# A routing block with a PSUM prefix over tiles, packed rank and overflow, and the first gathers moved into it

## The edit

The totals of the tiles are no longer copied to SBUF and added up by VectorE. The total per expert is summed in PSUM over eight matmuls, and the prefix over the earlier tiles is accumulated on top of the prefix within a tile by seven more matmuls. Counts of 64 are taken by a rounding division (three instructions) in place of comparisons with a list of thresholds. An expert's overflow offset, times 4,096, is added to the rank, so that one masked sum gives both, and they are split again. The row numbers in the table are laid out as choice * 1024 + token in place of 2 * token + choice, so that the gather index comes by a subtraction; the readers of the stored rows follow. The instructions for the overflow table (`nov`, `ce`, `cf`, `eov`) stand behind the gather index. GpSimd, in the same block, clears the gather buffers (VectorE did it in the expert block), and issues the gathers of the first two pairs as soon as the index is there. The gather buffers are allocated at the other end of SBUF.

```diff
@@ routing block, VectorE
+                def floor(out, x, scratch, scale, shift):
+                    then(nc.vector.tensor_scalar(scratch, x, scale, shift - 0.5, ALU.mult, ALU.add))
+                    then(nc.vector.tensor_scalar(scratch, scratch, ROUND, None, ALU.add))
+                    then(nc.vector.tensor_scalar(out, scratch, -ROUND, 0.0, ALU.add, ALU.max))
+
+                dve.wait_ge(s_rp, 1)
+                floor(nex[:], ps_tot[:, 0:NE], nxa[:], 1.0 / C, -0.5 / C)
+                then(nc.vector.tensor_tensor_scan(cum[:], one64[:], nex[:], 0.0, ALU.mult, ALU.add))
+                tt(ovs[:], cum[:], nex[:], ALU.subtract)
                 dve.wait_ge(s_rp, 2)
-                then(nc.vector.tensor_copy(tot[:], ps_tot[:]))
-                for t in range(NT):
-                    tt(pre[:, t + 1, :], pre[:, t, :], tot[:, t, :], ALU.add)
-                tt(rt[:], ps_pre[:], pre[:, 0:NT, :], ALU.add)
+                then(nc.vector.scalar_tensor_tensor(rt[:], ovs[:].unsqueeze(1).to_broadcast([P, NT, NE]), PACK, ps_pre[:], ALU.mult, ALU.add))
                 for k in range(2):
                     tt(w4[:, :, k, :], oh[:, :, k, :], rt[:], ALU.mult)
-                red(t2["rank"][:], w4[:], ALU.add)
-                rank = t2["rank"][:].rearrange("p t k -> p (t k)")
-                tt(cm[:], rank.unsqueeze(2).to_broadcast([P, 2 * NT, MX]), thr[:].unsqueeze(1).to_broadcast([P, 2 * NT, MX]), ALU.is_ge)
-                red(t2["m"][:].rearrange("p t k -> p (t k)"), cm[:], ALU.add)
+                red(t2["pk"][:], w4[:], ALU.add)
+                floor(t2["ovk"][:], t2["pk"][:], t2["a"][:], 1.0 / PACK, 0.5 / PACK)
+                then(nc.vector.scalar_tensor_tensor(t2["rank"][:], t2["ovk"][:], -PACK, t2["pk"][:], ALU.mult, ALU.add))
+                floor(t2["m"][:], t2["rank"][:], t2["a"][:], 1.0 / C, 0.5 / C)
                 then(nc.vector.scalar_tensor_tensor(t2["slot"][:], t2["m"][:], -float(C), t2["rank"][:], ALU.mult, ALU.add))
-
-                wide = [P, NE, MX]
-                tt(cn[:], pre[:, NT, :].unsqueeze(2).to_broadcast(wide), thr[:].unsqueeze(1).to_broadcast(wide), ALU.is_gt)
-                red(nex[:], cn[:], ALU.add)
-                then(nc.vector.tensor_tensor_scan(cum[:], one64[:], nex[:], 0.0, ALU.mult, ALU.add))
-                tt(ovs[:], cum[:], nex[:], ALU.subtract)
-                for k in range(2):
-                    tt(w4[:, :, k, :], oh[:, :, k, :], ovs[:].unsqueeze(1).to_broadcast([P, NT, NE]), ALU.mult)
-                red(t2["ovk"][:], w4[:], ALU.add)
...
+                dve.wait_ge(s_rp, 3)
+                tab = ps_tab[:, 0:NIP]
+                then(nc.vector.tensor_scalar(ta[:], tab, 0.5, 4.0 * T, ALU.is_lt, ALU.mult))
+                then(nc.vector.scalar_tensor_tensor(te[:], ta[:], -1.0, tab, ALU.add, ALU.add))
+                then(nc.vector.tensor_scalar(tg[:], te[:], T - 0.5, -float(T), ALU.is_ge, ALU.mult))
+                tt(gidx[:], tg[:], te[:], ALU.add, "gidx")
+                then(nc.vector.tensor_copy(sidx[:], te[:]))
                 then(nc.vector.tensor_copy(nov[:], cum[0:1, NE - 1:NE]))
                 wo_ = [1, NOV, NE]
                 tt(ce[:], iN[0:1, 0:NOV].unsqueeze(2).to_broadcast(wo_), cum[0:1, :].unsqueeze(1).to_broadcast(wo_), ALU.is_ge)
                 red(cf[:], ce[:], ALU.add)
                 then(nc.vector.tensor_scalar(eov[:], cf[:], float(NE - 1), None, ALU.min))
 
-                dve.wait_ge(s_rp, 3)
-                then(nc.vector.tensor_copy(tb[:], ps_tab[:, 0:NIP]))
-                then(nc.vector.tensor_scalar(te[:], tb[:], 0.5, 4.0 * T, ALU.is_lt, ALU.mult))
-                tt(te[:], te[:], tb[:], ALU.add)
-                then(nc.vector.tensor_scalar(te[:], te[:], -1.0, None, ALU.add))
-                then(nc.vector.tensor_copy(sidx[:], te[:]))
-                then(nc.vector.tensor_scalar(te[:], te[:], 0.5, -0.25, ALU.mult, ALU.add))
-                then(nc.vector.tensor_scalar(te[:], te[:], ROUND, None, ALU.add))
-                then(nc.vector.tensor_scalar(te[:], te[:], -ROUND, None, ALU.add))
-                then(nc.vector.tensor_copy(gidx[:], te[:]))
@@ routing block, GpSimd, behind its constants
+                for t in (xg[0], xg[1], xg_x):
+                    nc.gpsimd.memset(t[:], 0.0).then_inc(s_clear, 1)
+                pool.wait_ge(s_clear, NS + 1)
+                pool.wait_ge(s_rv, at["gidx"])
+                for k in range(NS):
+                    nc.gpsimd.tensor_copy(gi[k][:], gidx[:, k:k + 1]).then_inc(s_idx, 1)
+                for k in range(NS):
+                    pool.wait_ge(s_idx, k + 1)
+                    gather(xg[k][:], s_gat[k], gi[k][:, 0:1])
@@ routing block, TensorE
-                nc.tensor.matmul(ps_pre[:].rearrange("p t e -> p (t e)"), stri[:], flat, start=True, stop=True).then_inc(s_rp, 1)
-                nc.tensor.matmul(ps_tot[:].rearrange("p t e -> p (t e)"), on16[:], flat, start=True, stop=True).then_inc(s_rp, 1)
+                for t in range(NT):
+                    last = nc.tensor.matmul(ps_tot[:, 0:NE], on16[:], ohs[:, t, :], start=t == 0, stop=t == NT - 1)
+                last.then_inc(s_rp, 1)
+                earlier = ps_pre[:].rearrange("p t e -> p (t e)")
+                nc.tensor.matmul(earlier, stri[:], flat, start=True, stop=False)
+                for t in range(1, NT):
+                    last = nc.tensor.matmul(earlier[:, NE * t:], on16[:], flat[:, :NE * (NT - t)], start=False, stop=t == NT - 1)
+                last.then_inc(s_rp, 1)
@@ expert block
-                for k in range(NS):
-                    pool.wait_ge(s_clear, k + 1)
-                    fetch_tokens(k, slice(k, k + 1), k + 1)
...
-                pool.wait_ge(s_clear, NS + 1)
                 over_tokens(0)
...
-                for t in (xg[0], xg[1], xg_x):
-                    nc.vector.memset(t[:], 0.0).then_inc(s_clear, 1)
```

More of the change, by code:

```diff
@@ L19 @@
 ROUND = 8388608.0
+PACK = 4096.0
 class Steps:
@@ L1571, in hybrid_block_kernel, with at_edge, gather @@
         s_dn = [sem(f"s_dn{k}") for k in range(NS)]
+        edge = ExitStack()
+        def at_edge(name, shape, dt=F32):
+            return edge.enter_context(nc.sbuf_tensor(name, shape, dt, side="right"))
+        xg = [at_edge(f"xg{k}", [P, D]) for k in range(NS)]
+        xg_x = at_edge("xg_x", [C, D])
+        gi = [at_edge(f"gi{k}", [P, 1], I32) for k in range(NS)]
+        s_idx, s_clear = sem("s_idx"), sem("s_clear")
+        s_gat = [sem(f"s_gat{k}") for k in range(NS)]
+        def gather(to, count, index):
+            nc.gpsimd.indirect_dma_start(to, None, xn_rows, bass.IndirectOffsetOnAxis(index, 0),
+                                         bounds_check=T - 1, oob_is_err=False).then_inc(count, 16)
         wring = ExitStack()
@@ L1589, in hybrid_block_kernel @@
             iN = sb("iN", [P, NIP], ctx=c6)
-            thr = sb("thr", [P, MX], ctx=c6)
             val = sb("val", [P, NT, 2], ctx=c6)
@@ L1595, in hybrid_block_kernel @@
             t1 = {n: sb("r1_" + n, [P, NT, 1], ctx=c6) for n in ("gm", "gs", "gw", "gi", "m1", "i1", "m2", "i2", "ex", "dn", "rc")}
-            t2 = {n: sb("r2_" + n, [P, NT, 2], ctx=c6) for n in ("ev", "rank", "m", "slot", "ovk", "a", "b", "c", "up", "ep", "pair", "mp", "mn")}
+            t2 = {n: sb("r2_" + n, [P, NT, 2], ctx=c6) for n in ("ev", "rank", "m", "slot", "ovk", "pk", "a", "b", "c", "up", "ep", "pair", "mp", "mn")}
             big = sb("r_big", [P, NT, NG, 8], ctx=c6)
@@ L1599, in hybrid_block_kernel @@
             ohs = sb("r_ohs", [P, NT, NE], BF16, c6)
-            tot = sb("r_tot", [P, NT, NE], ctx=c6)
-            pre = sb("r_pre", [P, NT + 1, NE], ctx=c6)
             rt = sb("r_rt", [P, NT, NE], ctx=c6)
             w4 = sb("r_w4", [P, NT, 2, NE], ctx=c6)
-            cm = sb("r_cm", [P, 2 * NT, MX], ctx=c6)
-            cn = sb("r_cn", [P, NE, MX], ctx=c6)
-            nex, cum, ovs, one64 = (sb("r_" + n, [P, NE], ctx=c6) for n in ("nex", "cum", "ovs", "one64"))
+            nxa, nex, cum, ovs, one64 = (sb("r_" + n, [P, NE], ctx=c6) for n in ("nxa", "nex", "cum", "ovs", "one64"))
             itf = sb("r_itf", [P, 2 * NT, NIP], ctx=c6)
@@ L1609, in hybrid_block_kernel @@
             sl16 = sb("r_sl16", [P, 2 * NT, P], F16, c6)
-            tb, te = (sb("r_" + n, [P, NIP], ctx=c6) for n in ("tb", "te"))
-            ce = sb("r_ce", [1, NOV, NE], ctx=c6)
+            ta, te, tg = (sb("r_" + n, [P, NIP], ctx=c6) for n in ("ta", "te", "tg"))
+            ce = sb("r_ce", [1, NOV, NE], BF16, c6)
             cf = sb("r_cf", [1, NOV], ctx=c6)
             ps_pre = psum("ps_pre", [P, NT, NE], ctx=c6)
-            ps_tot = psum("ps_tot", [P, NT, NE], ctx=c6)
+            ps_tot = psum("ps_tot", [P, 512], ctx=c6)
             ps_tab = psum("ps_tab", [P, 512], ctx=c6)
@@ L1626, in _ @@
                         fetch_down(sp, k, c, NPR * c + k)
[L1628 to L1645, removed]
             @blk.vector
@@ L1671, in first @@
```

(52 more changed lines are left out.)

## The program it belongs to

```python
g_w, g_idx = lax.top_k(softmax(xf @ w_group_router), 1)
e_w, e_idx = lax.top_k(softmax(in_group), TOP_K)          # TOP_K = 2
expert = g_idx * EXPERTS_PER_GROUP + e_idx
order = jnp.argsort(flat_e)                               # tokens sorted by expert
xb = xf[buf_tok]                                          # gather the rows of each expert's tokens
a, b = jnp.split(x_blk @ w_up[e], 2, axis=-1)
yb = (jax.nn.silu(a) * b) @ w_down[e]
y = segment_sum(yb * buf_w, buf_tok)                      # weighted sum of a token's two results
```

## Baseline

| | |
|---|---|
| median of 3 runs | 1451.0 us (1449.7 to 1451.66) |
| span of the profiled execution | 1440.7 us |
| PE busy | 1168.7 us (81%) |
| VectorE (DVE) busy | 635.6 us (44%) |
| GpSimd (POOL) busy | 242.4 us (17%) |
| DMA, mean over the span | 189 GB/s |
| routing block | about 697 to 737 us of the span |
| expert block | about 737 to 1270 us of the span |

### Profiler output for the unedited kernel

One profiled execution on the slowest core, in us unless ns is written; L12 is line 12 of the kernel. 1 busy time (PEld: TensorE's weight loads), 2 busy tenths in 40 slices (PEclk: granted clock), 3 DMA queues, 4 the chain that ended last, 5 costly groups with the idle time before them and its releaser, 6 DMA issues. The chain is left out here.

```text
span 1440.7 us, 17450 instructions
## 1 busy us (share of the span) xinstructions
PE 1168.7 (81%) x6323; PEld 774.1 (54%) x6324; DVE 635.6 (44%) x899; ACT 324.8 (23%) x691; POOL 242.4 (17%) x340
## 2 busy tenths in 40 slices
PE   4999999998578776999229888778888878748997
PEld 3888888895377665788213333223233333316775
DVE  7398989983476564522651111111111111144553
ACT  5221221214445443321101100101011100033222
POOL 2100000003445642000011111111112111111111
PEclk7999999976689899999559999989999999978999
DMA  4212111100000010411658999999799999962321
GB/s 148 60 44 58 44 44 44 44 0 0 1 1 2 4 57 17 154 70 61 267 207 336 427 428 425 421 406 413 305 419 428 426 425 417 417 227 75 108 95 44
DMA packets 68059, 272.67 MB, mean 189 GB/s; under 512 B 11625, under 2 KB 38442, under 8 KB 51370
## 3 DMA queue, kind: packets, MB, share of 16 engines
q1 hardware_dynamic: 56096, 254.30, 44.3%
q0 software_dynamic: 9456, 16.80, 3.1%
q10 hardware_dynamic: 2458, 0.92, 0.3%
HBM read 264.12 MB, written 25.43 MB: 201 GB/s over the span
## 5 line engine op out<-in xcount | busy, mean ns | idle before, releaser
L2121 PE MATMUL ps_u<-wup,xgT 128*64 128x512 f32 x1024 | 256.2, 658 | 60.6 <-DMA wup<-in_w_up_dram 58.0
L2121 PEld LDWEIGHTS ps_u<-wup,xgT 128*64 128x64 f32 x1024 | 85.7, 150 | 230.0 <-issue 228.8
L92 PE MATMUL ps_b<-n_hi,wh 128*128 128x512 f32 x384 | 150.5, 392 | 6.1 <-DVEq L405 6.1
L92 PE MATMUL ps_b<-n_lo,wh 128*128 128x512 f32 x384 | 150.2, 391 | 0.0
L92 PE MATMUL ps_b<-n_hi,wl 128*128 128x512 f32 x384 | 150.1, 391 | 0.0
L2041 DVE TENSOR_TENSOR hb<-sil,ps_u 128x256 f32<-128x256 f32 x32 | 13.5, 421 | 298.6 <-ACT sil L1978 298.6
L92 PEld LDWEIGHTS ps_b<-n_hi,wh 128*128 128x128 f32 x384 | 72.6, 189 | 21.4 <-ACTq L40 6.5
L92 PEld LDWEIGHTS ps_b<-n_hi,wl 128*128 128x128 f32 x384 | 72.6, 189 | 15.3
L92 PEld LDWEIGHTS ps_b<-n_lo,wh 128*128 128x128 f32 x384 | 72.7, 189 | 15.1
L1978 ACT ACTIVATE sil<-ps_u 128x256 f32<-128x256 f32 x32 | 12.2, 383 | 286.3 <-PE ps_u L2121 286.3
L423 DVE SCALAR_TENSOR_TENSOR convT<-upad,vecT,convT 128x1024 f32 (+1 forms) x60 | 76.7, 1278 | 0.0
(11 more groups left out here) (368 smaller groups left out, 2034.6 us busy)
## 6 DMA issues: line engine op xcount, KB each, us to landing
wup<-in_w_up_dram SPq DMA_DIRECT2D x64, 2048.0 KB, 17.7
zT<-in_w_down_dram SPq DMA_DIRECT2D x32, 1024.0 KB, 17.3
convT<-in_w_down_dram SPq DMA_DIRECT2D x32, 1024.0 KB
wraw<-in_w_in_dram SPq DMA_DIRECT2D x25, 512.0 KB, 4.0
convT<-y_rows SPq DMA_DIRECT2D x16, 512.0 KB, 5.2
qkvT<-in_x_dram SPq DMA_DIRECT2D x8, 512.0 KB, 7.2
qkvT<-in_w_out_dram SPq DMA_DIRECT2D x8, 512.0 KB, 4.9
xr<-in_x_dram SPq DMA_DIRECT2D x8, 512.0 KB, 3.2
```

Of the source, the lines that this page charges most:

```text
L92: ins = nc.tensor.matmul(ps, lhs[a], rhs[b], start=first and k == 0, stop=last and k == 2)
L2121: last = nc.tensor.matmul(ps_u[k][HC[c], :], xgT[k][:, j, HC[c]], wup[k][c][:, j, :], start=j == 0, stop=j == NJ - 1)
```

## Timing with the edit

The edit saved 1.1% of the run time.

| | before | after |
|---|---|---|
| median, first comparison | 1450.35 us (4 runs, 1449.46 to 1451.66) | 1431.3 us (4 runs, 1430.08 to 1437.34) |
| ratio, first comparison | | 0.9888, 95% interval 0.986 to 0.9915 |
| ratio, repeated with other runs | | 0.9884, 95% interval 0.9861 to 0.9907 |
| span of the profiled execution | 1440.7 us | 1429.0 us (its own time 1430.73) |
| PE busy | 1168.7 us | 1171.8 us |

The ratio is worth 16 us of 1450 (interval 12 to 20), and the repetition says 17 (13 to 20). The medians themselves differ by 19 us here and by 15 in the repetition, both inside these intervals. The two spans differ by 11.7 us only.

What follows compares the result with a forecast made beforehand. The weight stream was taken to bound the expert loop, starting only with the first up product. The first transpose coming 17 us earlier, with the loop unchanged, gave 1451.0 - 17 = 1434 us, range 1430 to 1440.5.

Steps and rivals of the forecast that it cites:

- whatever brings the first product forward moves the stream and the end by nearly as much: Expert loop: its weight stream can't start before the first up product, so an earlier product shortens the kernel nearly equally.
- the strongest way to a slower kernel: Buffer clearing, SBUF placement or stored-row order slows VectorE, scatters or final stage by over 20 us; chance of slower 0.02.
- Nothing in the loop changes: Expert loop keeps its length, so the 17 us won before it come straight off 1451.0 us.
- The arithmetic ahead of the table of token numbers: Routing block: dropped sums and threshold counts bring the table's matmuls to 723.3 from 729.63 us, 6.3 us earlier.
- The gathers, and the gap up to the first product: Gathers leave near 727.5 us, meet only the prefetch's tail, land by 732; queues before were mostly idle until the first product.
- The table of overflow tokens behind the index: Routing block: with the overflow table moved behind it, the gather index is ready near 725.7 us in place of 736.7.
- VectorE, with the overflow table last, ends near 731, so the expert block starts near 731.8: Routing block's end: expert block follows VectorE's finish, with the first transpose at about 732.2 us in place of 749.2.

## Afterwards

### Why the prediction was right, and which step of it was off

**The main cause.** The kernel is 16 to 17 us faster because the expert block's first product starts 14 to 15 us earlier after the router's logits, and the stream of expert weights, which sets the length of the loop over the pairs of experts, starts with it. The first transpose, which opens the expert block, moved from 52.2 us behind the last copy of the logits to 37.8 (36.9 in a second profile), and the first fetch of up weights inside the loop from 65.0 to 49.5 (48.9). I forecast 1434 us, 17 less. The changed kernel measured 1431.3, and the two ratios to the kernel before say 16 (12 to 20) and 17 (13 to 20) less. The two profiles of it take 13.5 and 13.9 us less from the logits to the end, near the lower ends of these intervals.

**The step "whatever brings the first product forward moves the stream and the end by nearly as much".** This held. With 20.9 us of needless VectorE work in the routing chain and nothing else the profiled span grew by 20.7 us and the median by 25.5. In all eight profiles the loop takes 473 to 478 us from its first to its last fetch, whether it starts 49 or 70 us after the logits, and the rest 203 to 206 us. That also speaks against a large gain or loss by the order of the stored rows or the place of the buffers: from the first fetch to the end the kernel before takes 678.7 us, and the seven profiles with the new order and place take 678.2 to 681.4. (I had named these, with the clearing on GpSimd, as the strongest way to a slower kernel, at 1455 us.)

**The step "Nothing in the loop changes".** It was off by 2 us. From the first fetch to the end the changed kernel takes 2.0 us more than the one before (2.2 in the second profile). The eight profiles fall into two groups: 680.7 to 681.4 us in the five that issue both gathers in the routing block, 678.2 to 678.8 in the three that issue the second one, or both, in the expert block. So the loop and what follows give back about 2 of the 15.5 us. Why is not shown.

**The arithmetic ahead of the table of token numbers, forecast 6.3 us.** The matmuls that build the table came 6.7 us earlier. With the totals, prefix, thresholds and two sums of before put back alone, the index was 6.7 us later, the first transpose 6.7 to 7.6, and the kernel took 1436.1 us against 1430.5 for the changed one. By the two ratios that is 8 us (about 2 to 14).

**The gathers, and the gap up to the first product.** I said that the gathers of the first two pairs' token rows would leave early, meet only the end of the weights' prefetch, and land by 732 us, 35 behind the logits. The first did: it left 29.4 us behind the logits and landed at 35.1. The second landed at 37.4. With the gathers alone put back in the expert block the first transpose was 7.8 to 8.7 us later and the kernel took 1441.0 us. It is the largest part. The gather then leaves 7.2 us behind the index in place of 1.6, since it has to sit out the overflow table and the block's end, and it leaves within a microsecond of the overflow expert's 3 MB: it takes 10.5 us to land, where it took 5.7 in the routing block. Only 2.1 of those 4.8 us reach the first transpose, because in the changed kernel the block's end, below, holds it longer than the data does. I had also read the queues of the kernel before as mostly idle between the prefetch and the first product. They are so only up to 740 us (10 GB/s from 731 to 740). From 740 to 749 us they carry 375 GB/s, the gathers and these 3 MB, and that traffic is what the early gathers escape.

**The table of overflow tokens behind the index, about 5 us of an index forecast 11 us earlier.** The index did come 11.6 us earlier, but the order alone is worth 3.8 us of it (the overflow table used to cover the 1.2 us wait for the matmuls), and only 1.8 to 2.7 us of first transpose. The gather is now issued while VectorE compares two SBUF operands for the overflow table, and the issue takes 2.59 us instead of 1.31. It ends 1.2 us after that comparison does (729.62 and 730.81). The traffic is not the cause: with the chain delayed by 21 us the prefetch was long over and the issue still took 2.59 us. With the overflow table ahead of the index, and no VectorE work beside the issue, it took 1.31. It also took 1.31 in the kernel before, where VectorE cleared a buffer beside it (739.64 to 740.55), an instruction with no input. The Trainium skill, "GPSIMD Engine Reference", section 8 (Key points), says that GpSimd shares its SBUF interfaces with VectorE and contends with its instructions that have two SBUF inputs; the traces agree, with 1.3 us per collision here.

**The step that failed: "VectorE, with the overflow table last, ends near 731, so the expert block starts near 731.8".** VectorE ended 0.7 us sooner than I said, counted from the logits (33.3 us in place of 34), but the block began 37.8 us behind them in place of 34.8. A block with a gather in flight did not end before the gather had landed: the next block began 0.3 to 0.4 us after the landing of the last gather in all six profiles that have one, of five kernels (736.2 and 736.6 in the changed one, 739.2 and 739.55 in its second profile, 741.7 and 742.1 with the overflow table first, 727.7 and 728.0 with one gather only, 739.8 and 740.1 with the old arithmetic, 760.4 and 760.8 with the chain delayed), and 0.5 to 0.8 us after VectorE in the two kernels with no gather in the block. A fixed cost behind GpSimd's last issue does not fit: that distance is 3.6 to 4.5 us, and differs between the two profiles of the same changed kernel (4.5 and 3.6). The first pair's transposes so waited for the second pair's rows, which they don't need. With only the first gather in the routing block the first transpose came 1.3 to 2.2 us earlier, but the first fetch only 0.4 to 0.9, and the timed gain over the changed kernel wasn't resolved (1422.5 us in 4 runs, but a ratio of 0.979 to 0.9924).

**Why the total held all the same.** Partly by luck. The first transpose came 14.4 us earlier (15.3 in the second profile) where I had 17. A part of the difference was paid by what I had left out: between the first transpose and the first fetch the changed kernel needs 11.7 us (12.0 in the second profile) where the one before needs 12.8, since the first up product takes 8.62 us (8.97) instead of 9.73. The granted clock of TensorE is 0.50 (1.2 GHz) at its start and 1.00 (2.4 GHz) at its end in both, and the rise comes sooner in the changed kernel. This is no fixed property of the change: over the eight profiles that product takes 8.40 to 9.92 us. The windows over that product (length, busy PE, PEld, DVE, ACT, POOL, PE clock, DMA share, GB/s), before, where it starts at 751.99:

```profile
754.00:757.00 3.00, 3.00 (x8) 0.80 (x6) 0.00 (x0) 0.00 (x0) 0.00 (x0) 0.50 0.26 70
757.00:759.00 2.00, 2.00 (x12) 0.76 (x10) 0.00 (x0) 0.00 (x0) 0.00 (x0) 0.91 0.00 0
759.00:762.00 3.00, 3.00 (x17) 1.09 (x14) 0.00 (x0) 0.24 (x1) 0.00 (x0) 1.00 0.00 0
```

and after, where it starts at 739.38:

```profile
739.00:741.00 2.00, 1.62 (x4) 0.59 (x6) 0.27 (x1) 1.46 (x2) 1.03 (x1) 0.50 0.89 227
741.00:743.00 2.00, 2.00 (x8) 0.69 (x6) 0.00 (x0) 0.00 (x0) 0.00 (x0) 0.62 0.96 397
743.00:748.00 5.00, 5.00 (x25) 1.62 (x21) 0.00 (x0) 0.00 (x0) 0.00 (x0) 1.00 0.97 406
```

Up to the first fetch that makes 15.5 us (16.1 with the second profile), and with the 2 us that are lost behind it 13.5 (13.9) to the end. Against a measured gain with an interval of 12 to 20 us, a miss of 3 us in one step could not show in the total.

**What stays open.** By the ratios to the kernel before, each less that of the changed kernel (0.9884) and with the two intervals combined, the gathers are worth 11 us (about 6 to 16), the order of the overflow table 5 (0 to 10) and the delay 27 (22 to 32), where the profiles have 6.4 to 6.8, 3.2 to 3.6 and 20.8 to 21.2 from the logits to the end. Only for the delay is the profile's number outside the interval. The routing block starts up to 10 us apart between profiles of the same preceding code. At 324 us into the span all eight agree within 0.3 us, and by the second batch of output weights, issued at 574.6 to 583.6 us, they differ by 9, so the spread arises between these points, ahead of the change. Its cause isn't known, nor whether it goes with the kernel.

### What to carry to other kernels

When a loop is bound by its own stream and that stream can't start before a short serial stage is done, that stage is worth nearly its full length, and the transfers that it triggers are worth starting before the block ends; there they also escape what the next block sends first. Ask of an early transfer what its block's end waits for: one that the next block doesn't need at once may hold all engines back. And look at what the other engines run beside the issue, as a two-input VectorE instruction cost GpSimd's issue 1.3 us here.

### What the hardware did that I had not expected

- The end of a block came only after gathers that GpSimd had issued in it had landed: in the changed kernel 4.4 us after the last instruction of VectorE, and in five kernels 0.3 to 0.4 us after the landing. Without a gather in the block the end took 0.5 to 0.8 us.
- The first indirect DMA's issue on GpSimd took 1.31 us alone and 2.59 us when a VectorE instruction with two SBUF operands of 2,048 elements on one partition ran beside it.
- The landing of such a gather of 0.5 MB, counted from the start of its issue, took 4.2 to 5.8 us with no other traffic or only the last 2 us of the prefetch beside it, and 9.2 to 10.5 us beside 3 MB of weights.
